# Expert tables read in order and multiplied densely, in place of gathering rows for each token

## The edit

The 16,384 experts are 128 blocks of 128. For each block the rows of the first table are loaded as 32x32 patches and transposed by VectorE, TensorE multiplies the block with all 320 tokens, and ScalarE writes the GELU of the result to a store of 128 x 128 x 320 floats that takes the place of the arena and the weight ring. The choosing of picks is spread over blocks 3 to 104. Then, for groups of four tokens, two one-hot matrices are made for each token (GpSimd and ScalarE mark first keys, VectorE marks second keys scaled by gates), TensorE multiplies them into the token's gates over all experts, and VectorE multiplies these into the store. Last, the blocks of the second table are loaded in order and TensorE accumulates them against the store in eight banks; the result is transposed back and added to `h`. The prompt group's work now stands behind PEER in program order on all engines.

```diff
-ARENA = 29696
-
-
-C_ID, C_TRI, C_STRICT, C_TRIS, C_STRICTS, C_ONES, C_BM, C_ID2, C_IOTA, C_END = 0, 128, 256, 384, 448, 512, 640, 648, 712, 728
+MEM = 57048
...
             return signals[name]
 
-        cst = sb("cst", [128, C_END])
-        h = sb("h", [128, 3, D])
-        u = sb("u", [128, 3, D])
-        uT = sb("uT", [128, 16, NTOK])
-        wring = sb("wring", [128, NW, 2048])
-        gain = sb("gain", [128, 2, D])
-        small = sb("small", [128, 1280])
-        arena = sb("arena", [128, ARENA])
+        mem = sb("mem", [128, MEM])
+        cst = mem[:, 0:C_END]
+        small = mem[:, 776:2056]
+        h = mem[:, 2056:5128].rearrange("p (t d) -> p t d", t=3)
+        uT = mem[:, 5128:10248].rearrange("p (k n) -> p k n", k=16)
+        u = mem[:, 10248:13320].rearrange("p (t d) -> p t d", t=3)
+        gain = mem[:, 13320:15368].rearrange("p (i d) -> p i d", i=2)
+        STORE = MEM - BLOCKS * NTOK
+        wring = mem[:, STORE:STORE + 8192].rearrange("p (s n) -> p s n", s=NW)
+        arena = mem[:, STORE + 8192:MEM]
+        ARENA = MEM - STORE - 8192
         banks = ctx.enter_context(nc.psum_tensor("banks", [128, NB, 512], F32))
...
+        onehot = area(S0 + 11776, 2, 32, 16)
+        best_v = area(S0 + 12800, 2, 16)
...
+            def dense_scores(l, b):
+
+                pe.wait_ge(turned_ready.sem, l * BLOCKS + b + 1)
+                acc = claim(pe, ("ua", l, b))
+                w = turned[b % NUT].rearrange("p (j e) -> p j e", j=8)
+                for j in range(8):
+                    mm = pe.matmul(acc[:, 0:NTOK], w[:, j], xp[:, j, :], start=(j == 0), stop=(j == 7))
+                mm.then_inc(*full(("ua", l, b)))
+
+            def turn_picks(l, t):
+
+                pe.wait_ge(*dve_done.at(("gates", l, t)))
+                pe.wait_ge(*pool_done.at(("pick", l, t, QUADS[t] - 1)))
+                n = HPT[t] * TOPK
+                transposes(("pick", l, t), [(a * 128, picks[:, a, 0:n]) for a in range(3)])
+
+            def place_gates(l, g):
+
+                pe.wait_ge(hot1_ready.sem, l * GROUPS_OF_4 + g + 1)
+                pe.wait_ge(hot2_ready.sem, 4 * (l * GROUPS_OF_4 + g + 1))
+                bank = claim(pe, ("G", l, g))
+                for i in range(4):
+                    mm = pe.matmul(bank[:, i * 128:(i + 1) * 128], hot2[g % 2][:, i, :], hot1[g % 2][:, i, :], start=True, stop=True)
+                mm.then_inc(*full(("G", l, g)))
+
+            def dense_values(l):
+
+                acc = [claim(pe, ("v", l, c)) for c in range(8)]
+                pe.wait_ge(*dve_done.at(("hidden", l)))
+                for b in range(BLOCKS):
+                    pe.wait_ge(*v_in[b % NV].at((l, b)))
+                    for c in range(8):
+                        mm = pe.matmul(acc[c][:, 0:NTOK], v_rows[b % NV][:, c * 128:(c + 1) * 128], store[:, b, :],
+                                       start=(b == 0), stop=(b == BLOCKS - 1))
+                        if b == BLOCKS - 1:
+                            mm.then_inc(*full(("v", l, c)))
+                    if b < BLOCKS - 1:
+                        mm.then_inc(*v_used[b % NV].mark((l, b)))
...
+                for b in range(BLOCKS):
+                    for t in ALL:
+                        if b == TURN_AT[t]:
+                            turn_picks(l, t)
+                    dense_scores(l, b)
+                for g in range(GROUPS_OF_4):
+                    place_gates(l, g)
+                dense_values(l)
+                for half in range(2):
+                    for c in range(4 * half, 4 * half + 4):
+                        pe.wait_ge(*freed(("v", l, c)))
+                    for t in ALL:
+                        transposes(("back", l, t, half), [(j * 128, peerT[:, 4 * half + j, OFF[t]:OFF[t] + ROWS[t]]) for j in range(4)])
                 if l == 0:
-                    prompt = middle("P")
-                    advance(prompt, BESIDE_U)
-                    combine(l, 2, prompt)
...
+            def load_u(l, n):
+
+                x = n % NRAW
+                if n >= NRAW:
+                    sp.wait_ge(turned_ready.sem, l * BLOCKS + 2 * (n - NRAW) + 2)
+                for i in range(4):
+                    dst = raw_u[x][32 * i:32 * i + 32, :].rearrange("p (s d) -> p s d", s=8)
+                    src = I["peer_u"][l, 256 * n:256 * n + 256, 256 * i:256 * i + 256].rearrange("(s b) d -> b s d", b=32)
+                    sp.dma_start(dst, src).then_inc(*raw_in[x].mark((l, n), 16))
+
+            def load_v(l, b):
+
+                if b >= NV:
+                    sp.wait_ge(*v_used[b % NV].at((l, b - NV)))
+                elif b == 0:
+                    sp.wait_ge(turned_ready.sem, l * BLOCKS + BLOCKS)
+                elif b == 4:
+                    sp.wait_ge(*full_at(("ua", l, BLOCKS - 2)))
+                elif b == 5:
+                    sp.wait_ge(*full_at(("G", l, GROUPS_OF_4 - 1)))
+                sp.dma_start(v_rows[b % NV], I["peer_v"][l, 128 * b:128 * b + 128, :]).then_inc(*v_in[b % NV].mark((l, b), 16))
+
...
                 load_gain(FFN_GAIN, f"ffn{l}", I["norm_ffn"][l:l + 1, :])
+                first = load_index[(f"query{l}", 0, 0)]
+                load_weights(sp, first + NW)
+                for t in ALL:
+                    for half in range(2):
+                        sp.wait_ge(*full_at(("uT", f"ffn{l}", t, half)))
+                load_u(l, 0)
+                load_u(l, 1)
+                load_weights(sp, first + 8)
+                for n in range(2, BLOCKS // 2):
+                    load_u(l, n)
+                for b in range(BLOCKS):
+                    load_v(l, b)
+                load_weights(sp, first + 10)
...
-                gate_exp(l, 2)
-                prompt = middle("P") if l == 0 else embed(1, "P")
-                advance(prompt, BESIDE_U)
-                coefficients(l, 2, prompt)
-                advance(prompt)
-                if l == 1:
+                for b in range(BLOCKS):
+                    for t in ALL:
+                        if b == GATES_AT[t]:
+                            gate_exp(l, t)
+                        if b == TURN_AT[t]:
+                            take_picks(l, t)
+                        if b == first_block(SC[t]):
+                            act.wait_ge(*dve_done.at(("gate_in", l, t, QUADS[t] - 1)))
+                    bank = filled(act, ("ua", l, b))
+                    if b == 0:
+                        act.wait_ge(*full_at(("q", l, 15)))
+                    freeing(act.activation(store[:, b, :], bank[:, 0:NTOK], ACT.Gelu_apprx_tanh), ("ua", l, b))
+                for g in range(GROUPS_OF_4):
+                    act.wait_ge(gaps_ready.sem, l * GROUPS_OF_4 + g + 1)
+                    s(act.activation(hot1[g % 2], hot1[g % 2], ACT.Square))
+                    act.activation(hot1[g % 2], hot1[g % 2], ACT.Relu, bias=1.0, scale=-1.0).then_inc(*hot1_ready.mark())
+                for c in range(4):
...
+            def turn_rows_of_u(l, b):
+
+                x = (b // 2) % NRAW
+                dve.wait_ge(*raw_in[x].at((l, b // 2)))
+                if b >= NUT:
+                    dve.wait_ge(*full_at(("ua", l, b - NUT)))
+                rows = raw_u[x][:, (b % 2) * 1024:(b % 2) * 1024 + 1024].rearrange("p (s a j) -> p j s a", s=4, j=8)
+                dve.transpose(turned[b % NUT].rearrange("p (j s e) -> p j s e", j=8, s=4), rows).then_inc(*turned_ready.mark())
+
+            def mark_gates(l, g):
+
+                if g >= 2:
+                    dve.wait_ge(*full_at(("G", l, g - 2)))
+                for i in range(4):
+                    n = 4 * g + i
+                    dve.tensor_scalar(hot2[g % 2][:, i, :], cst[:, C_IOTA:C_IOTA + 128], pickT[:, 1, n:n + 1], pickT[:, 2, n:n + 1],
+                                      ALU.is_equal, ALU.mult).then_inc(*hot2_ready.mark())
+
+            def gate_store(l, g):
+
+                bank = filled(dve, ("G", l, g)).rearrange("p (n b) -> p n b", n=4)
+                rows = store.rearrange("p b n -> p n b")[:, 4 * g:4 * g + 4, :]
+                freeing(dve.tensor_tensor(rows, rows, bank, ALU.mult), ("G", l, g))
...
+                def following():
+                    yield from pick(l, 0, 1)
+                    yield from pick(l, 1)
+                    yield from pick(l, 2)
+                steps = following()
+                for b in range(NUT, BLOCKS):
+                    turn_rows_of_u(l, b)
+                    for t in ALL:
+                        if b == SCALE_AT[t]:
+                            normalise_gates(l, t)
+                    advance(steps, steps_before(b) - steps_before(b - 1))
+                advance(steps)
+                for b in range(3):
+                    dve.wait_ge(*full_at(("ua", l, BLOCKS - 1 - b)))
+                dve.wait_ge(*freed(("pick", l, 2)))
+                dve.wait_ge(*freed(("ua", l, BLOCKS - 1)))
+                for g in range(GROUPS_OF_4 + 1):
+                    if g < GROUPS_OF_4:
```

(134 more changed lines are left out.)

209 lines of the change are left out of this document (84 added, 125 removed).

## The program it belongs to

```python
PEER_HEADS, PEER_N_KEYS, PEER_N_EXPERTS, PEER_TOPK = 8, 128, 128 * 128, 16
def block(xb):                      # xb: tokens x 1024
    q = (xb @ w_query).reshape(blk, PEER_HEADS, 2, PEER_HALF).astype(f32)
    s = jnp.einsum('thcd,ckd->thck', q, sub_keys.astype(f32))
    top_s, top_i = lax.top_k(s, kk)                                   # kk = 16
    cand = top_s[:, :, 0, :, None] + top_s[:, :, 1, None, :]
    cand_idx = top_i[:, :, 0, :, None] * PEER_N_KEYS + top_i[:, :, 1, None, :]
    best_s, best_j = lax.top_k(cand.reshape(blk, PEER_HEADS, kk * kk), kk)
    idx = jnp.take_along_axis(cand_idx.reshape(blk, PEER_HEADS, kk * kk), best_j, axis=-1)
    gate = jax.nn.softmax(best_s, axis=-1)
    ue = expert_u[idx]              # rows of a 16384 x 1024 table
    ve = expert_v[idx]
    act = jax.nn.gelu(jnp.einsum('td,thkd->thk', xb, ue).astype(f32))
    coef = (gate * act).astype(xb.dtype)
    return jnp.einsum('thk,thkd->td', coef, ve)
```

## Where the time went without the edit

| | before |
|---|---|
| median of 3 runs | 3179.31 us (3164.21 to 3184.5) |
| the profiled execution | 3164.4 us, span 3162.5 us |
| TensorE (PE) busy | 1945.3 us, 62% |
| VectorE (DVE) busy | 1841.2 us, 58% |
| ScalarE (ACT) busy | 451.2 us, 14% |
| GpSimd (POOL) busy | 1570.8 us, 50% |
| mean granted TensorE clock | 0.806 of full speed |
| moved by software DMA queue q0 | 671.17 MB |
| moved by hardware queue q1 | 136.65 MB |
| HBM rate over the span | 255 GB/s |

### Profiler output for the unedited kernel

The page is one execution under the profiler, slowest core; times in us unless marked ns, Lnnn a source line. Parts: engine busy times, 40 slices in busy tenths (PEclk is TensorE's granted clock), DMA queues, the critical chain, the costliest instruction groups (busy, mean ns, idle before and its releaser), DMA issues. The chain is left out here.

```text
span 3162.5 us, 23605 instructions
## 1 busy us (share of the span) xinstructions
PE 1945.3 (62%) x6316; PEld 1031.6 (33%) x6316; DVE 1841.2 (58%) x4008; ACT 451.2 (14%) x1043; POOL 1570.8 (50%) x1480
## 2 busy tenths in 40 slices
PE   8998787870068800697676788790047910498546
PEld 4576663450023300233332356470013400233211
DVE  2488852179875388724646342259877288733763
ACT  2133210110011100121111233110011100111000
POOL 0013430037776777667636000016776777777673
PEclk9999888995589955898889767895569965799779
DMA  4331232358998999999978605248997999999896
GB/s 122 116 119 53 67 110 77 118 209 279 357 338 312 359 344 361 338 367 354 320 283 317 190 30 149 92 165 273 338 345 285 364 353 362 356 348 363 309 368 222
DMA packets 301923, 808.96 MB, mean 256 GB/s; under 512 B 26041, under 2 KB 91401, under 8 KB 301793
## 3 DMA queue, kind: packets, MB, share of 16 engines
q0 software_dynamic: 184320, 671.17, 58.2%
q1 hardware_dynamic: 117502, 136.65, 13.4%
HBM read 795.45 MB, written 12.17 MB: 255 GB/s over the span
## 5 line engine op out<-in xcount | busy, mean ns | idle before, releaser
L694 PE MATMUL banks<-arena 128*128 128x512 f32 (+1 forms) x1792 | 826.6, 615 | 957.3 <-ACT arena L1178 657.9
L1896 POOL DMA_INDIRECT arena<-peer_u,arena x640 | 775.4, 1212 | 848.3 <-DVE arena L1587 562.6
L1896 POOL DMA_INDIRECT arena<-peer_v,arena x640 | 682.5, 1066 | 332.5 <-issue 178.3
L1608 DVE SCALAR_TENSOR_TENSOR arena<-arena,u 128x1024 f32<-128x1024 f32 x640 | 771.4, 1225 | 121.9 <-DMA arena<-peer_u,arena 104.1
L694 PEld LDWEIGHTS banks<-arena 128*128 128x128 f32 (+1 forms) x1792 | 324.7, 188 | 1458.4 <-issue 1370.3
L1637 DVE SCALAR_TENSOR_TENSOR u<-arena,u 128x1024 f32<-128x1024 f32 x192 | 246.8, 1286 | 482.4 <-DMA arena<-peer_v,arena 459.3
L500 PE MATMUL banks<-wring,uT 128*128 128x512 f32 (+3 forms) x864 | 384.7, 603 | 11.8 <-DMA wring<-ssm_w_out 5.2
L1178 ACT ACTIVATE arena<-cst,arena 128x128 f32<-128x128 f32 (+1 forms) x448 | 170.4, 392 | 701.6 <-PE banks L694 421.9
L500 PEld LDWEIGHTS banks<-wring,uT 128*128 128x128 f32 (+1 forms) x864 | 150.4, 178 | 239.2 <-issue 234.7
L478 PE MATMUL banks<-cst,u 128*128 128x128 f32 (+1 forms) x296 | 50.4, 341 | 148.8 <-DVE u L1363 131.4
L714 PE MATMUL banks<-uT,wring 128*128 128x320 f32 x512 | 139.0, 433 | 2.7 <-ACT uT L1060 2.7
(11 more groups left out here) (205 smaller groups left out, 1762.1 us busy)
## 6 DMA issues: line engine op xcount, KB each, us to landing
wring<-ssm_w_in SPq DMA_DIRECT2D x24, 1024.0 KB
wring<-peer_w_query SPq DMA_DIRECT2D x16, 1024.0 KB
wring<-ple_w_gate SPq DMA_DIRECT2D x16, 1024.0 KB
wring<-w_q SPq DMA_DIRECT2D x12, 1024.0 KB
arena<-peer_u,arena POOLq DMA_INDIRECT x640
arena<-peer_v,arena POOLq DMA_INDIRECT x640
wring<-ssm_w_out SPq DMA_DIRECT2D x8, 1024.0 KB
u<-state_ssm SPq DMA_DIRECT2D x16, 512.0 KB, 5.8
```

The costliest lines, as they stand in the source:

```text
L694: mm = pe.matmul(acc[n][0:R, :], diag[:, d, 0:R], rows_buf[:, k, n * 512:(n + 1) * 512], start=False, stop=False, skip_group_check=True)
L1608: dve.scalar_tensor_tensor(rows_buf[:, k, :], rows_buf[:, k, :], 1.0, u[:, t, :], ALU.mult, ALU.mult, accum_out=cols[:, bass.ds(i, 1), k]) ...
L1896: pool.indirect_dma_start(rows_buf[:, k, :], None, tables[which], bass.IndirectOffsetOnAxis(ap=expert[:, t % 2, at:at + 1], axis=0))\
```

## On the chip

The edit cost 25.8% of the run time.

The changed kernel takes 3993.66 us (10 runs, 3988.74 to 4000.81) against 3175.04 us of the kernel before (10 runs, 3164.21 to 3186.64): a ratio of 1.2576, 95% interval [1.2554, 1.2598], so it is 26% slower, by 819 us.

A forecast was written before the change was run, and what follows sets the result against it. TensorE was taken to set the end in both dense passes. Layer 0 at 1431 us (+373) and layer 1 at 1396 us (+358), added to the 3179 us median, gave about 3910 us, range 3790 to 4090 us.

The forecast's parts named there:

- their ends: Ends of the dense stages in each layer's channel mixer: about 10 us, within a sum of 1306 us.
- the term that decides: Dense passes over all 128 expert blocks, for scores and for values: 558 us each on TensorE.
- The price of a pass: Each dense pass, 128 x 8 matmuls of 128x320 at the query projection's 0.545 us each: 558 us.
- a granted clock that falls under long work: TensorE in the dense passes: if its granted clock sagged, the time would rise; no size given.
- The loads kept ahead: Both tables in the dense passes: plain reads of 67 MB at about 120 GB/s should keep ahead.
- The strongest way to a faster kernel: Dense matmuls at 0.36 us without waits: 4096 save 760 us, kernel ends at 3150 us; faster given 0.02.
- Placement was mis-sized: Between the passes, 80 groups placing gates at 2.25 us, with two buffers and handovers: 180 us a layer.
- The exposed work in layer 0: Prompt projections after layer 0's mixer: 108 matmuls of 0.92 us, with waits 125 us, making 1431 us.
- Layer 1's end: Behind layer 1's mixer the embeddings add some 90 us, making 1396 us, or +358.

## Looking back

### Why the prediction was right, and which terms were off

The main cause, outright: a dense pass over all 16,384 experts takes TensorE 1,024 matmuls of 128x320 in f32, 553 us at full clock, and there are two passes a layer. So the multiplications alone take 1106 us a layer, more than the 995 and 987 us that the old kernel needs for a whole gathering mixer when nothing runs beside it (measured by moving the prompt's work of the old kernel behind it). That TensorE paces a pass was shown by leaving out half of the matmuls of the second pass with every load kept: the kernel fell from 3993.66 to 3442.09 us, the pass from 553 to 279 us. The first pass was not tested so, but its matmuls run back to back as well, at the same 0.540 us. With placement left out altogether, at 3567.59 us, the dense kernel still loses by 12%.

The loss of 819 us divides so:

| part | us | from |
|---|---|---|
| dense passes over the gathering mixer, 4 x 553 - 995 - 987 | 230 | windows of both kernels |
| placement, 2 x 211 | 422 | windows; 426 when left out |
| the prompt's work no longer runs beside the mixer | 126 | the old kernel with that alone changed |
| rest, by subtraction | 41 | of it about 15 in the two query stages, by the windows |

The windows are of single profiled executions, whose spans differ by 831 us, and there the exposed work of the prompt costs 153 us and not 126; so the last two rows are sure only to some 30 us. Placement is the largest single part, but not the one that decides: the passes alone already exceed what they replace.

The prediction of 3910 us lay 84 us under the measured time. In the profiled executions it had placement 61 us too short, layer 0's exposed work 62 and the two query stages 15, and against that the four passes 19 and their ends 20 us too long. The range held these errors; the term that decides was right to 1%.

Point by point:

- **The price of a pass was right.** The prediction took the query projection, which has the same shape (128 matmuls in 70 us), and multiplied: 558 us. Measured were 553 to 554 us in all four passes, TensorE busy the whole time. A stage of the same kernel with the same shape, already full, was a good measure of the price.
- **The clock held.** The prediction named a granted clock that falls under long work as a danger. It stayed at 1.00 through all four passes.
- **The loads kept ahead, as said.** 120 GB/s flowed in the passes; with half the matmuls 237 GB/s did, with TensorE still full.
- **The strongest way to a faster kernel did not come.** It was matmuls well under 0.545 us when fed without waits, 0.36 us for a gain. They took 0.540 us; the query stage had already been their full rate.
- **Placement was mis-sized, and for the wrong reason.** The prediction gave a group of four tokens 2.25 us, from the round trip of two buffers, with VectorE's product at 0.7 us. It took 211 us for 80 groups, 2.64 us each, which is VectorE's work alone: four markings of 0.34 us and a product of 1.294 us. Four buffers instead of two changed nothing (4000.25 us), while VectorE was busy 206 of 211 us. The product took 1.294 us, not 0.7, because it walks the store at a stride of 320 floats: on neighbouring floats it took 0.681 us, placement about 151 us and the kernel 3883.94 us. The failed step is copying the price of an operation of equal shape without asking whether its access is contiguous.
- **The exposed work in layer 0 was too small.** The prediction gave the prompt's projections 100 us of matmuls and 25 us of waits. From the end of the mixer to the next layer's queries the old kernel takes about 2053 - 1740 = 313 us, the new one 2505 - 2005 = 500 us: 187 us more. The matmuls were right (100 us); but in the 177 us up to the end of the prompt's rotary step TensorE waits not 25 us but 65, in the main three times 8 to 9 us at normalisations and once 34 us for VectorE's head norms and rotary step. When hidden work becomes a chain, its waits between engines count in full.
- **But exposing it is not all loss.** The old kernel with only the prompt's work moved behind the mixer took 126 us more, not 187 us or more. The third tile's gathers ran quicker alone: layer 0's mixer went from 1060 to 995 us.
- **Layer 1's end was right.** 90 us for both embeddings and some 10 us for the ends were foreseen, 91 us came.

What bounded the old mixer the prediction never settled, and the obvious reading was wrong. Its windows show a DMA share of 0.94 and 345 GB/s. Halving the bytes of every gathered row (share 0.60, 172 GB/s, and 102,400 packets instead of 184,320) left the rate of gathers as it was, 355 against 356 in the same 540 us, and the kernel at 3159.72 us against 3184.03. What stayed is the sequence of 1,280 gather instructions on GpSimd: busy 394 us in these 540 us, the issue gaps of some 0.30 us add 103 us, and other waits, for free slots in the main, the remaining 44. VectorE was busy for only 347 of the 540 us, TensorE for 286. That GpSimd's issue paces the stage is argued from this, by exclusion of bytes and packets and from its timeline, and not shown: with half rows these other waits fell to 21 us while GpSimd's busy time rose to 413, and why is open; fewer, larger gathers were not tried. It also says what the change could not win: it saved nothing by halving HBM traffic, because traffic was not the limit.

The slow product is in line with a statement of the Trainium skill, page SBUF — State Buffer, section "Door 1: The DMA port swizzle (why `[64,N]` ≈ `[32,N]`)": SBUF has lines of 16 bytes, and an access that moves to a new line pays. The Trainium skill gives no size for this case there; here it is 1.294 against 0.681 us for 512 floats, with 1,280 bytes from one float to the next. Other strides were not tried. For the contiguous form the Trainium skill, page VectorE: DVE Perf Modes, section "The TRN2 errata — SBUF-src ops pay a fixed extra latency per instruction", gives (N + 151) / 0.96 for an f32 tensor_tensor of N elements, which is an estimate of 691 ns for 512; the trace has 681 and, in the kernel before, 692 ns.

### What to carry to other kernels

Before trading a gather for a dense product, price the dense passes from a full stage of the same shape and compare them with the whole stage that they replace, run alone; here 2 x 553 us of a full TensorE stood against some 990 us, and no overlap of the other work could win that back. A DMA share near 1 does not name the limit: halve what is suspected (bytes) and see if the number of gathers in the same stretch moves. The price of an operation is to be taken from one of the same shape and the same stride. When work that ran beside a stage is moved behind it, add its waits between engines, not only its busy time.

### What the hardware did that I had not expected

- A product of 512 floats with a stride of 1,280 bytes on both its SBUF sides took VectorE 1.294 us against 0.681 us contiguous.
- VectorE's markings ran longer when GpSimd's subtraction began with them, and TensorE's clock followed. Timeline of the changed kernel:

```profile
3204.87 1.11 DVE L1674 TENSOR_SCALAR mem<-mem 128x128 f32<-128x128 f32 x4
...
3205.72 1.16 POOL L1947 TENSOR_TENSOR mem<-mem 128x512 f32<-128x512 f32 x1 [1.19 <-PE banks L707]
...
3206.08 1.13 PE L707 MATMUL banks<-mem 128*128 128x128 f32 x8 [0.44 <-ACT mem L1261]
...
3207.24 1.94 DVE L1674 TENSOR_SCALAR mem<-mem 128x128 f32<-128x128 f32 x4
3207.29 1.04 POOL L1947 TENSOR_TENSOR mem<-mem 128x512 f32<-128x512 f32 x1 [0.42 <-PE banks L707]
...
3209.28 2.05 PE L707 MATMUL banks<-mem 128*128 128x128 f32 x8 [2.07 <-issue]
```

Four markings took 1.11 us where GpSimd's operation began 0.85 us after them, near their end, and 1.94 us where it began 0.05 us after them. The Trainium skill, page SBUF — State Buffer, section "Who interferes with whom", says that a VectorE instruction in a two-port mode and a GpSimd instruction exclude each other on a shared pair of ports for their whole length. By that rule the markings behind the first would wait for up to the 1.04 us of GpSimd's operation, and 0.83 us were lost. The rows agree with it, but no run here isolates it, and none shows in which mode the markings run.

- Behind such a pair TensorE waited 2.07 us, and its next four placing matmuls took 2.05 us, where the four before had taken 1.13 us. The granted clock was 0.66 over the whole stage. With the product on neighbouring floats TensorE's waits between groups were 0.6 to 0.7 us, the clock 0.96 and four placing matmuls took 1.16 us. The faster product thus brought more than its own time to TensorE, though VectorE set the pace.
- A gather instruction of 128 rows held GpSimd for between 0.94 and 1.99 us; what decides it stays open.
